# Moving two waits of the vector engine: the bias wait ahead of the weight splits, and one weight split behind the last gated product

### What is the reference?

```python
# branch gates and merge
gates = sigmoid(h @ w_gate_branch + b_gate)        # three branches i
merged = sum(gate[i] * (branch[i] @ w_branch[i]) for i in range(3))
x = x + merged @ w_out
# feed forward, FF = 2816 = 22 chunks of 128
h = rmsnorm(x, norm_ffn)
x = x + (silu(h @ w_ffn_gate) * (h @ w_ffn_up)) @ w_ffn_down
```

### What does the change do?

In the loop over the three branches, the wait for `bgate` is moved ahead of the splits of that step. In the sixth step of the feed forward (n is 5), `weights.until(45)` is moved from before the gated product to after it and after `signal("ffg_used")`. The splits of slabs 45 and 46 were already ordered by `weights.until(44, 1)`, so this call has exactly one split left: the first half of slab 47. No instruction that computes is added or removed; the loop runs for both layers.

```diff
@@ -3389,10 +3389,9 @@
                 for i in range(3):
+                    e.wait_ge(S("bgate_in"), 48 * l + 16 * i + 16)
                     for n in range(2):
                         weights.until(21 + 4 * i + n)
-                        if n == 0:
-                            e.wait_ge(S("bgate_in"), 48 * l + 16 * i + 16)
                         cols = slice(n * BANK, (n + 1) * BANK)
                         for t in range(NT):
                             V.give(tt(gate[:, t, cols], V.take(), bgate[:, cols], ALU.add))
@@ -3454,11 +3453,11 @@
                     for j in range(0, min(4, FC - 4 * n), 2):
                         if n < 5:
                             weights.until(36 + 2 * n, j // 2)
-                        else:
-                            weights.until(45)
                         V.give(tt(ffT[:, 4 * n + j:4 * n + j + 2, :].rearrange("p k t -> p (k t)"),
                                   ffg[:, n % 2, j:j + 2, :].rearrange("p k t -> p (k t)"), V.take(), ALU.mult))
                     signal("ffg_used")
+                    if n == 5:
+                        weights.until(45)
                     if n:
                         feed_forward_low(n - 1)
                     if n == 2 and l == 0:
```

### What did one profiled run look like?

One profiled execution on the slowest core, in us unless ns is written; L12 is line 12 of the kernel. 1 busy time (PEld: TensorE's weight loads), 2 busy tenths in 40 slices (PEclk: granted clock), 3 DMA queues, 4 the chain that ended last, 5 costly groups with the idle time before them and its releaser, 6 DMA issues. The chain is left out here.

```text
span 2624.8 us, 39237 instructions
## 1 busy us (share of the span) xinstructions
PE 2506.9 (96%) x15703; PEld 1829.1 (70%) x15703; DVE 1283.8 (49%) x1857; ACT 1018.3 (39%) x1264; POOL 180.9 (7%) x210
## 2 busy tenths in 40 slices
PE   5999999999999999889999999999999999999998
PEld 4766786433333333359897888899898988887996
DVE  3444674121111112135678675646456686665553
ACT  3433552221211212133556453444345555634342
POOL 0000010000000000000074000000000560000000
PEclk9999999999999999999999999999999999999999
DMA  7343647999999999964434025545544341255452
GB/s 292 143 178 132 245 174 305 419 420 421 420 421 420 421 420 412 395 260 161 148 142 161 34 86 210 193 165 189 183 166 157 134 160 62 74 208 189 172 184 105
DMA packets 78944, 602.49 MB, mean 230 GB/s; under 512 B 15956, under 2 KB 21652, under 8 KB 24664
## 3 DMA queue, kind: packets, MB, share of 16 engines
q1 hardware_dynamic: 78808, 600.53, 58.7%
HBM read 599.45 MB, written 1.05 MB: 229 GB/s over the span
## 5 line engine op out<-in xcount | busy, mean ns | idle before, releaser
L2160 DVE TENSOR_TENSOR weight_slabs_rounded<-weight_slabs,arena_rounded 128x2048 fp32r<-128x2048 f32 x206 | 475.5, 2314 | 342.7 <-ACT arena_rounded L2157 335.8
L2157 ACT ACTIVATE arena_rounded<-weight_slabs 128x2048 fp32r<-128x2048 f32 x206 | 392.7, 1914 | 343.3 <-PE psum_vector L555 215.0
L553 PE MATMUL psum_scalar<-arena_rounded,arena_rounded 128*128 128x256 f32 (+1 forms) x1456 | 473.0, 325 | 22.0 <-DVE weight_slabs_rounded L2160 11.8
L553 PE MATMUL psum_vector<-arena_rounded,arena_rounded 128*128 128x512 f32 (+3 forms) x1264 | 454.0, 359 | 5.8 <-DVE weight_slabs_rounded L2160 4.3
L555 PE MATMUL psum_vector<-arena_rounded,arena_rounded 128*128 128x512 f32 (+1 forms) x896 | 347.1, 387 | 0.0
L554 PE MATMUL psum_vector<-weight_slabs_rounded,arena_rounded 128*128 128x512 f32 x880 | 342.5, 389 | 0.0
L1955 DVE TENSOR_TENSOR arena<-psum_scalar,arena 64x512 f32<-64x512 f32 x96 | 65.5, 683 | 553.7 <-ACT arena L1885 549.2
L553 PEld LDWEIGHTS psum_scalar<-arena_rounded,arena_rounded 128*128 128x128 f32 x1456 | 280.1, 192 | 54.5 <-issue 28.3
L555 PE MATMUL psum_scalar<-arena_rounded,weight_slabs_rounded 128*128 128x256 f32 x992 | 281.9, 284 | 0.0
L554 PE MATMUL psum_scalar<-arena_rounded,arena_rounded 128*128 128x256 f32 x992 | 281.9, 284 | 0.0
L553 PEld LDWEIGHTS psum_vector<-arena_rounded,arena_rounded 128*128 128x128 f32 (+2 forms) x1264 | 237.2, 188 | 43.3 <-issue 9.3
(11 more groups left out here) (490 smaller groups left out, 3211.2 us busy)
## 6 DMA issues: line engine op xcount, KB each, us to landing
weight_slabs<-in_layer_slabs SPq DMA_DIRECT2D x100, 2048.0 KB, 7.7
arena<-in_expert_slabs SPq DMA_DIRECT2D x192, 1024.0 KB, 20.1
weight_slabs<-in_expert_slabs SPq DMA_DIRECT2D x96, 1024.0 KB, 19.2
weight_slabs<-in_mixer_slabs SPq DMA_DIRECT2D x32, 2048.0 KB, 8.1
weight_slabs<-in_layer_slabs SPq DMA_DIRECT2D x6, 1024.0 KB, 5.4
arena<-in_b_gate SPq DMA_DIRECT2D x6, 512.0 KB, 8.6
arena<-in_mem SPq DMA_DIRECT2D x2, 1024.0 KB, 11.6
arena<-in_x SPq DMA_DIRECT2D x1, 1024.0 KB, 4.9
```

Source lines behind the costliest of these rows:

```text
L553: pe.matmul(out, left[0], right[0], start=start, stop=False)
L2157: e.activation(fr(high), low, ACT.Copy).then_inc(S("weights_high"), 1)
L2160: e.tensor_tensor(fr(low), low, fr(high).bitcast(F32), ALU.subtract).then_inc(S("weights_split"), 1)
```

### How fast was the old version?

| what | value |
|---|---|
| median of three runs | 2626.64 us (2626.14 to 2627.18) |
| the profiled execution | 2626.64 us, span 2624.8 us |
| TensorE (PE) busy | 2506.9 us, 96% of the span |
| VectorE (DVE) busy | 1283.8 us, 49% |
| ScalarE (ACT) busy | 1018.3 us, 39% |
| GpSimd (POOL) busy | 180.9 us, 7% |
| HBM | 229 GB/s over the span |

### What was expected?

TensorE, busy for 96% of the span, was taken to set the time. Added idle of 2.46 and 2.60 us, 5.1 together, on 2626.6 gave 2631.7 us, between 2630.2 and 2633.2; the moved bias wait added nothing.

### Did it help?

Slower: a run takes 0.53% more time than it did.

The changed kernel took 2641.64 us in the median of five runs (2637.42 to 2645.70), the kernel before 2627.18 us beside it. The ratio is 1.0053, with a 95% interval of 1.0039 to 1.0068: some 14 us slower, between 10 and 18. The forecast was 2631.7 us. Ratios and intervals are estimated from the fast runs of either kernel, and are not the quotients of the medians that stand beside them.

What follows compares the result with a forecast made beforehand.

Steps and rivals of the forecast that it cites:

- idle time ahead of the down product: Feed forward, both layers: TensorE would idle 3.25 us instead of 0.79 and 0.65, waiting for slab 47's first half; 5.1 us together.
- moved bias wait: Loop over the branches: waiting for the bias row before the splits would cost nothing, delaying one split up to 1.9 us.
- the estimate of 0.04 us: Start of the down product: the gated product would start about 0.04 us after TensorE has run dry.
- The rival: Down product's start: a PSUM bank freed by the gated product releases TensorE, giving 2625.2 us; no separate chance given.
- nothing behind the idle time has slack to absorb it: After the down product's start: loads and high parts follow TensorE's own progress, so the added 5.1 us would stay.

### Why was the prediction too low?

The change cost about 14 us (ratio 1.0053, 1.0039 to 1.0068), where 5.1 us was forecast. By the two traces of the changed kernel the two layers lost 12.7 to 12.8 us: 5.3 in the idle time ahead of the down product, 4.7 to 4.9 because the moved wait for the bias row held two splits of weights back, and 2.8 to 3.3 because TensorE's clock fell behind that idle time. The forecast had only the first; it put the moved bias wait at nothing, which failed, and had no term for the clock.

**The idle time ahead of the down product: right.** It was said that the split of the down product's first weights (the first half of slab 47), not the gated product of the feed forward, releases TensorE, and that with the order turned round the idle time would be 0.04 + 0.82 + 2.29 + 0.10 = 3.25 us, 5.1 us more over two layers. The traces show 3.37 and 3.34 us, and starts that are 2.57 and 2.70 us later, 5.3 us together. The one term that was off is the estimate of 0.04 us: the gated product starts 0.15 us after TensorE has run dry (1836.02 to 1836.17). The rival, that TensorE waits for a PSUM bank which the gated product frees, fell with it: that product now comes first, and TensorE starts 3.2 us behind its start, as soon as the split is done.

**The bias wait: wrong, and this was the step that failed.** It was said that the wait for the bias row, moved ahead of the splits, costs nothing, since the split that it holds back (start 1589.39 us) is ordered two halves ahead of its use and would start up to 1.9 us late. But the moved wait stands ahead of two splits. The first of them ran at 1584.08 us in the kernel before, 7 us before the bias row could land, and it was not in the rows that were read. In the changed kernel VectorE stands still for 9.08 us from 1586.4 us, does both splits from 1595.45, and TensorE, which needed the first at about 1596.4, stands idle for 1.37 us, until 1597.89. The same happens in the third branch and in the other layer, with 0.80 to 0.85 us each. With only this wait moved the kernel took 1.0025 times as long (1.0014 to 1.0035): 6.6 us by the ratio, 4.0 by the medians, 4.6 by the stretch with the bias rows in its trace. With the wait in its new place but the row issued 11 us earlier the ratio was 1.0006 (0.9997 to 1.0015) and no wait was left: the late row is the cause, through the splits behind the wait.

The Trainium skill, PSUM — Partial Sum Buffer, section "Engine vs sequencer instructions", says that the queues of ScalarE, VectorE and GpSimd are strict FIFO. The trace agrees: ScalarE had the high parts ready at 1587.66 and 1593.04 us, but both splits stood behind a wait that concerned neither until 1595.45.

**The clock behind the idle time: missing from the sum.** It was said that nothing behind the idle time has slack to absorb it. That held: the start is later by as much as the idle time grew, and in the changed kernel's trace what the three losses leave over is -0.1 us. But the matmuls behind it were taken to run at the speed of before, at no cost and without a reason given. In the three traces with the split behind the gated product and nothing to fill the gap, six starts behind 3.3 to 3.4 us of idle time, the granted clock fell to 0.50 (1.2 GHz) for some microseconds in five, and the next 70 matmuls took 1.5 to 2.8 us more than their 16.0; in one it stayed at 1.00. In the other five traces, ten starts behind 0.65 to 1.1 us of idle time, it fell in none. With three products whose results are not used (2.7 us) put into the gap, the start was unmoved and the clock stayed at 1.00. So the fall comes of the idle time, though not each time. The Trainium skill, TensorE: Matmul & The Clock Gate, section "What's actually happening", describes TensorE's clock as gated to 1.2 GHz when idle and released to 2.4 GHz by activity; these traces agree in both levels and in the direction.

What is not shown is that filling the gap makes the kernel faster. The ratios fell (1.0044 to 1.0032 with the split alone, 1.0064 to 1.0049 with both moves), but each pair's intervals overlap. In both traces with these added products TensorE also waited longer at the turn of the layers (2.5 instead of 1.2 to 1.7 us), because the load of the next slab took 8.9 instead of 7.6 to 8.0 us; why it did stays open. Also open is a rest: in the two comparisons of both moves the medians lie 14 and 17 us above the kernel before, while the two layers lost 12.7 to 12.8 us in the traces. Each move alone cost 4.0 and 9.0 us by the medians, 13.0 together. The part of the program ahead of the changed steps, the same in all kernels, varies by 9 us between traces, and this can cover it, but no run here separates it.

### What carries over to other kernels?

Moving a wait ahead of a call that does work in advance holds back all of that call's work. List every instruction between the old and the new place in the trace, with its start, and set each beside the time at which the awaited thing lands, not only the last one. Splits that run ahead for TensorE can stand ahead of a wait for a late load at no cost; and a TensorE gap that grows from under 1 to over 3 us should be priced with slower matmuls behind it as well (here 1.5 to 2.8 us in five of six cases).

### What did the runs show of the hardware that was not expected?

An idle time of 3.3 to 3.4 us was followed by the 1.2 GHz level in five of six cases, and one of 2.48 us in one case too (first matmul 0.77 us at the turn of the layers), while 2.55 us at the same place in another trace was not. The cost went with how long the lower level lasted behind the start: 2.75 us where thirteen matmuls took 0.63 to 0.77 us, 1.5 to 1.7 us where seven or eight took 0.57 to 0.77. In three of the five cases the first matmul still took 0.47 us and those of 0.6 us came later.

The 512 KB bias row of the second and third branch, issued 0.4 us behind a slab of 2 MB on the same queue, took 8.3 to 9.7 us to land in all eight traces, also where it was issued 11 us earlier (8.4 to 9.5 us): the earlier issue helped because it was earlier, not because the load got faster. The same row of the first branch, issued with no slab close ahead of it, landed in 3.3 to 3.7 us.
